# Hybrid decoder layer on eight cores: key and value weight slots of 512 rows, own inputs turned by block out of PSUM, and a readout that makes the last sums

### What is the reference?

```python
h = rms_norm(x, attn_norm)
u, q, kc, vc, ks_, vs_, kw, vw, gates = split(h @ w_in)
y_ssm = s5_glu(u, ...)      # Bu by group; complex diagonal recurrence; y = Re(C x) + D u; gelu; y @ w_glu; a * sigmoid(b)
y_nsa = nsa_mixer(q, kc, vc, ks_, vs_, kw, vw, gates, ...)  # compressed, selected and window attention
x = x + concat([y_ssm, y_nsa]) @ w_out
h = rms_norm(x, ffn_norm)
x = x + (silu(h @ w_gate) * (h @ w_up)) @ w_down
return rms_norm(x, final_norm)
```

### What does the change do?

The kc and vc weights, and the ks and kw weights, come as four slots each of 512 rows of w_in by 512 columns (`cmp`, `key`), as those of the values did; all four 256-column results then add up in two PSUM banks, first set by a matmul with zeros. The order of the stream, the places in SBUF and the ring's lists are new. The block weights have one buffer of 8 KiB instead of two. The own inputs of a block are turned on VectorE straight out of PSUM (for blocks 2 to 7), GpSimd has no part of the recurrence left beside the rotations, and of the rotation back four products are made but not added: the readout takes four matmuls where it took two. The mixing of a head group follows its softmax, interleaved with the output projection.

```diff
-STREAM += [("q", 0), ("q", 1), ("q", 2), ("q", 3), ("kc", 0), ("q", 4), ("q", 5), ("kc", 1), ("q", 6), ("q", 7)]
-STREAM += [("vc", 0), ("vc", 1), ("ks", 0), ("ks", 1), ("kw", 0), ("kw", 1), ("v", 0)] + [("glu", n) for n in range(UT)]
-STREAM += [("w1", 0), ("w1", 1), ("v", 1)] + [("out", n) for n in range(4)] + [("v", 2)]
-STREAM += [("out", n) for n in range(4, 8)] + [("v", 3)] + [("out", n) for n in range(8, KT)]
+STREAM += [("cmp", 0), ("cmp", 1), ("q", 0), ("q", 1), ("cmp", 2), ("q", 2), ("q", 3), ("cmp", 3), ("q", 4), ("q", 5)]
+STREAM += [("q", 6), ("q", 7), ("key", 0), ("key", 1), ("v", 0), ("v", 1), ("key", 2), ("v", 2)]
+STREAM += [("glu", n) for n in range(UT)] + [("key", 3), ("v", 3), ("w1", 0), ("w1", 1)] + [("out", n) for n in range(KT)]
-LO_ON_POOL = (33, 35, 37, 39)
+POOL_LOWS = (27,)
+LO_ON_POOL = (23, *POOL_LOWS)
-GIVEN_UP = {0: 1, 1: 2, 2: 2, 3: 2}
-FREED = {("u", 3): [(8, None), (9, None)], ("q", 5): [(10, "u")], ("kc", 1): [(11, "weights"), (12, "blocks")],
-         ("glu", 1): [(1, "c")], ("glu", 2): [(0, "own states")], ("glu", 3): [(13, "y")],
+LAST_TAKE = {0: place("u", 0), 2: place("cmp", 1), 3: place("glu", 7)}
+FREED = {("u", 3): [(8, None), (9, None)], ("u", 5): [(11, "x")], ("cmp", 1): [(10, "u")],
+         ("key", 0): [(12, "blocks")], ("key", 1): [(0, "weights")], ("v", 0): [(14, ("input", 0))],
+         ("v", 1): [(15, ("input", 1))], ("v", 2): [(16, ("input", 2))],
+         ("glu", 3): [(13, "y")],
+         ("v", 3): [(17, ("input", 3)), (18, ("input", 3))],
          ("out", 7): [(3, "keys")], ("out", 11): [(2, "mixed")]}
-FREED.update({("v", n): [(14 + n, ("input", n))] for n in range(4)})
-FREED["v", 3] += [(18, ("input", 3))]
...
-        w_blk = at(147, "w_blk", [P, 2, QP, 2, 2, NS])
-        bu = at(163, "bu", [P, PAIRS, 2, OWN])
+        w_blk = at(147, "w_blk", [P, QP, 2, 2, NS])
+        bu = at(163, "bu", [P, 2, PAIRS, OWN])
...
+                if i == place("cmp", 2):
+
+                    sp.wait_ge(wt_done, 1)
+                    load_b(3)
...
+                if i == place("v", 2):
+
+                    sp.wait_ge(rot_done, 1)
+                    sp.wait_ge(wt_done, 4)
+                    sp.dma_start(c_sb[:].rearrange("p r i h -> p (r i h)"), c_in[:, :]).then_inc(c_sem, 16)
...
-            pool.wait_ge(bu_done, 8)
-            v_im = zv[:, 1]
-            step(tt(v_im, rot[:, 0], bu[:, :, 1], ALU.mult))
...
-            tt(bu[:, g, 1], bu[:, g, 1], own1[:], ALU.add).then_inc(x_im_done, 1)
-            lo(33)
...
+            def own_turned(m):
+
+                b = block_of(m)
+                g = slice(4 * b, 4 * b + 4)
+                if m < 2:
+                    dve.wait_ge(bu_done, m + 1)
+                    src = bu[:, :, g, :]
+                else:
+                    dve.wait_ge(s_ps, m + 1)
+                    bank = 4 + 2 * (m % 2)
+                    src = ps[:, bank:bank + 2, :].rearrange("p b (r c) -> p (b r) c", r=2)[:, :, 0:2 * (NCH + OWN)].rearrange(
+                        "p r (i c) -> p i r c", i=2)[:, :, :, NCH:]
+                ta, tb = (part[:, n, 0:8 * OWN].rearrange("p (i r t) -> p i r t", i=2, t=OWN) for n in range(2))
+                for n, t in ((0, ta), (1, tb)):
+                    step(tt(t, rot[:, n, g, :].unsqueeze(1).broadcast_to([P, 2, 4, OWN]), src, ALU.mult))
+                step.wait()
+                step(tt(bu[:, 0, g, :], ta[:, 0], tb[:, 1], ALU.add))
+                step.then(tt(bu[:, 1, g, :], ta[:, 1], tb[:, 0], ALU.subtract))
...
+            for m in range(8):
+                lo(20 + m)
+                if m == 2:
+                    dve.wait_ge(rot_done, 1)
+                if m >= 2:
+                    own_turned(m)
+                chunk_sum(m)
+                if m == 3:
+                    own_turned(0)
+                    own_turned(1)
...
-            step(tt(bu[:, :, 0], rot[:, 0], zv[:, 0], ALU.mult))
-            step(tt(bu[:, g, 1], rot[:, 0, g], zv[:, 1, g], ALU.mult))
-            step(tt(own2, rot[:, 1], zv[:, 1], ALU.mult))
-            step.then(tt(decay[:, g], rot[:, 1, g], zv[:, 0, g], ALU.mult))
-            tt(bu[:, :, 0], bu[:, :, 0], own2, ALU.subtract)
-            tt(bu[:, g, 1], bu[:, g, 1], decay[:, g], ALU.add).then_inc(states_done, 1)
+            step(stt(own2, rot[:, 1], -1.0, bu[:, 1], ALU.mult, ALU.mult))
+            step.then(tt(turned2[:], rot[:, 1], bu[:, 0], ALU.mult))
+            lo(32)
+            step(tt(bu[:, 0], rot[:, 0], bu[:, 0], ALU.mult))
+            tt(bu[:, 1], rot[:, 0], bu[:, 1], ALU.mult).then_inc(states_done, 1)
+
+            for n in range(33, 36):
+                lo(n)
             dve.wait_ge(y_ps, 1)
...
+            def quarter(kind, i, bank):
...
+                    for t in (2, 3, 0, 1):
+                        if i == 0 and hf == 0 and t % 2 == 0:
+                            if kind == "key" and t == 0:
+                                pe.wait_ge(qt_done, 1)
+                            clear(bank + t // 2)
+                        o = ps[:, bank + t // 2, SEQ * (t % 2):SEQ * (t % 2 + 1)]
+                        for kk_ in range(2):
+                            k, c = 4 * i + 2 * hf + kk_, slice(COLS * kk_ + P * t, COLS * kk_ + P * (t + 1))
+                            mm(o, w_hi[:, n % 3, c], h_hi(k), start=False, stop=False)
+                            mm(o, w_hi[:, n % 3, c], h_lo(k), start=False, stop=False)
...
             def readout():
                 pe.wait_ge(states_done, 1)
-                pe.wait_ge(x_im_done, 1)
                 pe.wait_ge(c_done, 1)
                 for t in range(UT):
-                    for n in range(2):
+                    for n, x in enumerate((bu[:, 0], own2, bu[:, 1], turned2)):
                         for q in range(4):
-                            last = mm(ps[32 * q:32 * q + 32, 5, OWN * t:OWN * (t + 1)], c_blk[:, 4 * t + q, n, :],
-                                      bu[:, 4 * t + q, n, :], start=(n == 0), stop=(n == 1))
+                            last = mm(ps[32 * q:32 * q + 32, 5, OWN * t:OWN * (t + 1)], c_blk[:, 4 * t + q, n // 2, :],
+                                      x[:, 4 * t + q, :], start=(n == 0), stop=(n == 3))
                 last.then_inc(y_ps, 1)
```

More of the change, by code:

```diff
@@ L90 @@
     _b = TAKES[_i][0]
-    if [b for b, _ in TAKES[:_i + 1]].count(_b) != GIVEN_UP.get(_b):
+    if len(TAKES) <= LAST_TAKE.get(_b, SLOTS) or _i > LAST_TAKE.get(_b, 0):
         TAKES.append((_b, ("slot", _i)))
     TAKES += FREED.get(STREAM[_i], [])
-def place(kind, n):
-    return STREAM.index((kind, n))
 def used(i):
@@ L116, in given_up @@
 def given_up(b):
-    return [i for i in range(SLOTS) if TAKES[i][0] == b][GIVEN_UP[b] - 1]
+    return max(i for i in range(LAST_TAKE[b] + 1) if TAKES[i][0] == b)
 class Steps:
@@ L166, in build @@
         xt = at(96, "xt", [P, KT, SEQ])
-        b_all = at(96, "b_all", [P, PAIRS, 2, NS])
+        b_sb = [at(kib, f"b_sb{n}", [P, QP, 2, NS]) for n, kib in enumerate((179, 96, 100, 179))]
         sq = at(112, "sq", [P, 2, KT // 4, SEQ])
@@ L216, in build @@
         x1 = at(179, "x1", [P, COLS])
+        zeros = at(146.5, "zeros", [P, P], F32R)
         rows_at = [139.375 * 1024]
@@ L284, in build @@
         last_half_in = sem("last_half_in")
-        b_half_in = [sem(f"b_half{n}_in") for n in range(2)]
+        b_sem = [sem(f"b{n}_in") for n in range(4)]
         x_in = [sem(f"x{n}_in") for n in range(4)]
@@ L374, in load @@
                         sp.wait_ge(du_done, 1)
-                    elif free == "weights":
-                        sp.wait_ge(wt_done, 4)
+                    elif free == "x":
+                        sp.wait_ge(h_done, 4)
+                        sp.wait_ge(xo_done, 1)
+                        sp.wait_ge(sqs_done, 4)
                     elif free == "blocks":
                         sp.wait_ge(blk_done, 8)
[L379 to L383, removed]
+                        sp.wait_ge(half_used, 2 * SPLIT.index(place("key", 0)) + 1)
+                    elif free == "weights":
+                        sp.wait_ge(s_ps, 8)
                     elif free == "y":
@@ L391, in load @@
                     elif free[0] == "input":
-                        sp.wait_ge(half_used, 2 * (PROJ + free[1] + 1))
+                        sp.wait_ge(half_used, 2 * SPLIT.index(place("v", free[1])) + 2)
                     else:
@@ L565, in input_weights @@
                 step.then(tt(t2, f[:, :, 1], b[:, :, 1], ALU.mult))
-                if n > 0:
-                    pool.wait_ge(blk_done, 2 * n)
-                step.then(tt(w_t[:, 0], t1, t2, ALU.subtract))
+                if n > 1:
+                    pool.wait_ge(blk_done, 2 * (n - 1))
+                to = w_t[n % 2]
+                step.then(tt(to[:, 0], t1, t2, ALU.subtract))
                 step(tt(t1, f[:, :, 0], b[:, :, 1], ALU.mult))
                 step.then(tt(t2, f[:, :, 1], b[:, :, 0], ALU.mult))
-                step.then(tt(w_t[:, 1], t1, t2, ALU.add))
```

(239 more changed lines are left out.)

137 lines of the change are left out of this document (58 added, 79 removed).

### What does the profiler show before the change?

The page is one execution under the profiler, slowest core; times in us unless marked ns, Lnnn a source line. Parts: engine busy times, 40 slices in busy tenths (PEclk is TensorE's granted clock), DMA queues, the critical chain, the costliest instruction groups (busy, mean ns, idle before and its releaser), DMA issues.

```text
span 659.0 us, 8848 instructions; the slowest of 8 cores (655.4 to 659.0 us)
## 1 busy us (share of the span) xinstructions
PE 468.4 (71%) x3898; PEld 241.5 (37%) x3898; DVE 173.2 (26%) x279; ACT 107.3 (16%) x188; POOL 120.2 (18%) x137
## 2 busy tenths in 40 slices
PE   4999899988579889756666564656666666666664
PEld 3899769977246464312121121211121100000000
DVE  4879857999642600100000000000000000000000
ACT  5834425441032420100000000000000000000001
POOL 6654847984310200000000000000000000000000
PEclk9899989998589977865556557575555655555557
DMA  7999829872399999999999999999999999999994
GB/s 233 341 332 322 278 91 300 282 248 105 139 320 340 339 341 345 325 327 348 344 346 348 314 341 350 345 343 326 341 346 344 346 341 333 346 345 336 353 327 156
DMA packets 31263, 203.05 MB, mean 308 GB/s; under 512 B 3633, under 2 KB 6001, under 8 KB 7544
## 3 DMA queue, kind: packets, MB, share of 16 engines
q1 hardware_dynamic: 30312, 201.28, 90.5%
q10 hardware_dynamic: 688, 0.62, 0.3%
q0 software_dynamic: 224, 0.57, 0.3%
HBM read 201.61 MB, written 0.85 MB: 307 GB/s over the span
## 4 chain that ended last, share of the span: by engine, by line
DMA 60%; PE 9%; DVE 2%; ACT 1%; issue 1%; POOL 0%; DVEq 0%; ACTq 0%; SPq 0%
DMA ring<-stream 60%; PE ps L1202 9%; DVE kk L899 1%; ACT w_hi L634 0%; PE ps L1205 0%; POOL low L469 0%; ACT L872 0%; DVE low L899 0%; ACT vtok L634 0%; ACT ptc L634 0%; ACT pr L739 0%; DVE lg L899 0%; ACT junk L869 0%; DVE nmax L1067 0%; ACT pt L634 0%
## 5 line engine op out<-in xcount | busy, mean ns | idle before, releaser
L1202 PE MATMUL ps<-ring,h_t 128*32 128x256 f32 x1408 | 153.9, 587 | 95.3 <-DMA ring<-stream 94.5
L1202 PEld LDWEIGHTS ps<-ring,h_t 128*32 128x32 f32 x1408 | 51.2, 150 | 192.0 <-DMA ring<-stream 131.7
L1202 PE MATMUL ps<-ring,ff_t 128*32 128x512 f32 (+1 forms) x360 | 82.5, 1008 | 49.1 <-DMA ring<-stream 49.1
L1202 PE MATMUL ps<-h_parts,w_hi 128*128 128x256 f32 x512 | 75.1, 301 | 5.6 <-DVE ksw L899 3.3
L1202 PEld LDWEIGHTS ps<-h_parts,w_hi 128*128 128x128 f32 x512 | 69.3, 205 | 11.1 <-DVE ksw L899 3.5
L899 DVE TENSOR_TENSOR ff<-ps,sg 128x128 f32<-128x128 f32 x11 | 3.2, 292 | 250.6 <-ACT sg L888 250.6
L899 DVE TENSOR_TENSOR low<-ring,w_hi 128x1024 fp32r<-128x1024 f32 x36 | 50.1, 1395 | 29.9 <-ACT w_hi L634 29.5
L1202 PEld LDWEIGHTS ps<-ring,ff_t 128*32 128x32 f32 x360 | 9.2, 137 | 122.8 <-DMA ring<-stream 91.6
L634 ACT ACTIVATE w_hi<-ring 128x1024 fp32r<-128x1024 f32 x40 | 42.2, 1057 | 45.7 <-PE ps L1202 35.4
L888 ACT ACTIVATE sg<-ps 128x128 f32<-128x128 f32 x11 | 3.1, 278 | 246.8 <-PE ps L1202 246.8
L1202 PE MATMUL ps<-h_parts,low 128*128 128x256 f32 x256 | 37.8, 293 | 0.0
(11 more groups left out here) (219 smaller groups left out, 414.1 us busy)
## 6 DMA issues: line engine op xcount, KB each, us to landing
ring<-stream SPq DMA_DIRECT2D x183, 1024.0 KB, 32.7
ring<-stream SPq DMA_DIRECT2D x6, 512.0 KB, 15.2
xt<-xt SPq DMA_DIRECT2D x4, 512.0 KB, 10.1
b_all<-b SPq DMA_DIRECT2D x2, 1024.0 KB, 15.3
bias_copies<-bias_sb ACTq DMA_DIRECT2D x1, 576.0 KB, 18.5
c_sb<-c SPq DMA_DIRECT2D x1, 512.0 KB, 4.9
bt<-bias_copies SPq DMA_DIRECT2D x4, 128.0 KB, 6.2
gate_w<-gatew SPq DMA_DIRECT2D x1, 384.0 KB, 24.1
```

Source lines behind the costliest of these rows:

```text
L1202: return nc.tensor.matmul(o, a, b, start=start, stop=stop)
```

### How fast was the old version?

| | |
|---|---|
| time, median of 3 | 663.21 us (661.84 to 663.77) |
| time of the profiled execution | 660.9 us, span 659.0 us |
| TensorE busy | 468.4 us (71%) |
| VectorE busy | 173.2 us (26%) |
| ScalarE busy | 107.3 us (16%) |
| GpSimd busy | 120.2 us (18%) |
| stream queue (q1) | 201.28 MB, 90.5% of 16 engines' span |
| spans of the cores | 655.4 to 659.0 us |

### What was expected?

From about 175 us on the weight stream alone was taken to set the end. The sum was 663.2 - 18.5 (slots) + 3 (longer readout) = 648 us, with VectorE even; range 637 to 659 us.

### Did it help?

Run time went down by 1.4%.

| | before | after |
|---|---|---|
| time, median of 8 | 662.8 us | 653.2 us |
| ratio, with its 95% interval | | 0.9855 (0.984 to 0.987) |
| time of the profiled execution | 660.9 us | 651.5 us |
| span of the slowest core | 659.0 us | 649.7 us |
| start of the gelu behind the readout, by core | 173.6 to 176.1 us | 183.3 to 188.2 us |

The kernel is faster by 9.6 us. The forecast was 648 us, with a range of 637 to 659. One of the eight executions after the change was slow (664.7 us, the cores of one die at a lower granted clock), and the ratio leaves it out.

What follows compares the result with a forecast made beforehand.

Steps and rivals of the forecast that it cites:

- The count of slots: Weight stream up to the readout: 41 slots come instead of 35, 6 x 3.1 = 18.5 us gained.
- VectorE came out even: Recurrence on VectorE: work dropped (3, 3 and 2.8 us) offsets eight added turns of blocks (estimated 9 us).
- two terms behind that: On VectorE: eight turns of blocks add an estimated 9 us; dropping three wide products saves 3 us.
- the readout has 128 matmuls for 64, perhaps 3 us more ahead of the gelu: State readout on TensorE, before the linear unit: twice the matmuls, perhaps 3 us lost.
- The rival that fell: From a follow-up run's forecast: larger DMA holes from 75 to 120 us explain the shortfall; 660 to 662 us; no chance given.

### Why the time fell, and by less than forecast

**Main cause.** The run is closed by the weight stream, so it gets shorter by the bytes brought in before TensorE is held up at the state readout. The change lets 15 slots of 1.05 MB lie ahead there instead of 10. With four of those buffers given to the ring only later, the kernel took 1.0034 of the time before (0.9855 with them), so that the whole gain of 9.6 us was gone; with two given later, 0.9945. That is 3.0 us a slot, about the time of one transfer. All else of the change was in these two kernels, so the rest gains nothing where only 11 slots lie ahead.

**The count of slots was right.** The prediction took from the ring's lists that 41 slots would have come when the linear unit begins, instead of 35, worth 18.5 us. After the change 48.0 MB had come by 180 us (rates times lengths of the windows) and 2.1 MB more until the readout ended; less some 7 MB of other loads this is 41 slots. Before, 41.7 MB had come by 165 us and 1.5 MB more from 170 to 176 us, when its gelu started: between 34 and 35 slots.

**VectorE came out even, but two terms behind that were wrong and offset each other.** The prediction set an estimated 9 us of turns out of PSUM against three wide products (3 us) and other work that falls away. VectorE's busy time was 173.2 us before and 173.9 after, and the states were ready at 169.6 us on the slowest core instead of 171.3. But the turns took 12.5 us, and the products and sums over all pairs fell from 19.7 us to 4.9. There are fewer of them, and each got faster: one product of 128x1024 took 2.3 us on VectorE before, and 1.2 us now. First before, then after:

```profile
162.60 2.27 DVE L899 TENSOR_TENSOR part<-rot,zv 128x1024 f32<-128x1024 f32 x1
164.88 1.22 DVE L890 TENSOR_TENSOR turned<-rot,bu 128x1024 f32<-128x1024 f32 x1
```

GpSimd was at work on its own products and a low part from 157.6 to 167.1 us before, and has none in that stretch after; that this is why the products were slower is not shown. So "even" was in part luck. That the recurrence is in one place did not make the gain, as the kernels with buffers given late have it too.

**The step that failed is "the readout has 128 matmuls for 64, perhaps 3 us more ahead of the gelu".** The readout multiplies the states by the output weights, and the gelu behind it opens the linear unit. On the slowest cores of each kernel the gelu starts 11.6 us later: 187.7 us instead of 176.1. Three parts add up to it. TensorE starts the readout 6.1 us later (177.4 for 171.4 us), since it works on the third value slot, which the new order puts ahead; the prediction moved value slots forward and counted what their buffers bring, but not that TensorE would still be at them when the states are ready. The readout takes 9.8 us from first to last matmul instead of 1.9, of which 7.0 us are one pause; that is 7.8 us more. And 2.3 us come back, as VectorE before was at other work when the readout ended, and now adds at once. While TensorE is held, no slot of a full ring is given back: the DMA engines left 5.4 us unused from 180 to 200 us, before the change 0.6. The granted clock fell as well, from 1.00 until 184 us to 0.50 from 186 to 190 us, while TensorE had nothing to do.

**What that step cost.** With the last sums put back on VectorE, and so 64 matmuls in the readout, the gelu starts at 176.7 to 180.1 us, the readout takes 1.3 us without a pause, and the kernel takes 0.9762 of the time before, 647.0 us scaled to the chip of the first measurement. Undoing this one part thus adds 6.2 us to the gain of 9.6 (some 4 to 9 us by the intervals), where the prediction had put 3. Up to 2 us of it are the clock: the first 56 matmul records of the linear unit took 8.2 us behind the long readout, where they began at a granted clock of 0.50, and 6.2 us behind the short one, at 1.00. The gain with the short readout, 15.8 us, stands against the 18.5 forecast for the slots; that is 2.7 us less, and the later start of the readout, which this run leaves, is a candidate for it that no run isolates. The sums in the readout relieve VectorE where TensorE no longer waits for it: done on VectorE they end at 175.2 us, 2 us before TensorE asks for them.

**The rival that fell.** The queues' unused time from 75 to 120 us grew from 13.5 to 23.4 us, and one could put the shortfall down to that. With one more wait put on the queue there, which made the hole larger by 4.5 us of transfers, the ratio was 0.9867 (0.9839 to 0.9896) against 0.9855: nearly all the bytes were made up by 165 us, since from 150 us on the ring is full and the queue waits for slots. A hole ahead of a full ring cost nothing here that the interval shows.

**What the pause is.** It comes with the run of 128 short matmuls: with 64 it is gone, with 64 and 64 around half a value slot it is 0.9 to 3.2 us in all. It doesn't need a busy stream: with the queues at about half load it was still 4.3 to 6.0 us. It comes at one place of the program: 25 of the 256 records are left behind it on all eight cores. A transfer of the instruction queue lies in it, between 184.0 and 184.5 us on the core that stood from 179.6 to 186.6:

```profile
q8 instruction: 1, 0.02, 0.9%
```

(from the queues' table of 179.5 to 186.6 us). All this fits TensorE running out of instructions. The Trainium skill, "Runtime: NRT & Kernel Launch", section "Instruction fetch mechanics", says that an engine's instructions are refilled in blocks of 16 KiB through a DMA queue of its own, and that this is mostly hidden. The trace agrees with the block (0.02 MB, one transfer) and with a queue of its own (q8). If the pause is such a refill, it was not hidden here, with 5.1 to 7.3 us on eight cores. Why the transfer comes only 4.4 us after TensorE has stopped isn't settled, nor is the cause shown beyond this: no run moved the readout against the borders of the blocks.

The part of the value slot in the lateness, 6.1 us, was read from the traces alone. Splitting the readout around half of that slot doesn't isolate it, as it also gives back the slot's buffers 5 us later; that kernel came to 0.9833, and its interval (0.9816 to 0.9849) overlaps that of the changed kernel (0.984 to 0.987). The changed kernel itself was not timed on the two chips of the experiments; that its ratio is the same there is assumed.

### What carries over to other kernels?

Where a prefetch ring feeds a stream that closes the run, price a change at its last stall: slots ahead at that point times the transfer of one, less how much later the stall ends. As an estimate from the counts above, 41 slots instead of 34.5 at 3.1 us are 20 us; less the 11.6 us by which the gelu is later this leaves 8.5 (measured 9.6), and less 3.0 us with the short readout 17 (measured 15.8). A hole ahead of a full ring cost nothing here. Before work is taken off an engine, look for whether its consumer is waiting for it at that moment; here the consumer was late by 8 us, and the relief was paid for on the engine that sets the pace. Work moved ahead of a stall brings its buffers forward, but it also moves the end of the stall if it outlasts the wait.

### What did the runs show of the hardware?

In a long run of short matmuls TensorE stood with no wait that the profile names. Of 128 matmuls of 128x32 by 128x32, two records each, 231 records ran in 2.2 us, and then TensorE stood for 5.1 to 7.3 us on every core, while the 128 records of 64 matmuls ran through in 1.3 us. The pause is listed as "issue", so it shows in the chain of waits and not among the semaphores. TensorE came out of it at a granted clock of 0.50, where it had been 1.00, and the next 56 records took 8.2 us instead of 6.2. The two chips with the experiments took 671.98 and 666.6 us for the kernel that took 662.8 us in the first measurement: differences of 1% between chips are as large as the effects here, so times of different chips can't be compared, only ratios to a kernel timed on the same chip.
